# Latent attention: the value products of two query blocks in one group, turned probabilities in a buffer of their own for each head and block

## The chip, the cores and the metric

The kernel runs on one core of one Trainium2 chip. The metric is the device time of one execution in microseconds. The profile is of one execution of its own.

## What is computed

Two transformer blocks in a row on a sequence of 512 tokens of width 1024: the first with a chunkwise mLSTM and a sparse attention, the second with an SSD scan, a latent attention and a gated feed-forward part. The change lies in the latent attention of the second block, 16 heads with causal softmax over blocks of 128 queries:

```python
def blocked_causal_attention(q, k, v):          # q, k: 96 wide, v: 64 wide, 16 heads
    ...
    def one_block(i):
        start = i * ATTN_Q_BLOCK                # 128 queries
        qb = lax.dynamic_slice_in_dim(q, start, ATTN_Q_BLOCK, axis=1)
        s = jnp.einsum('bqhd,bkhd->bhqk', qb, k).astype(jnp.float32) * scale
        qpos = start + jnp.arange(ATTN_Q_BLOCK)
        s = jnp.where(qpos[:, None] >= key_pos[None, :], s, -jnp.inf)
        p = jax.nn.softmax(s, axis=-1).astype(v.dtype)
        return jnp.einsum('bhqk,bkhd->bqhd', p, v)
```

Its output goes through `w_mla_proj`. Beside it the gates (`gates + gate_b`, 2048 columns of the input projection) are computed, which scale the outputs of the scan and of the attention.

## The kernel before, in words

Every engine has its own program, written out by hand, and they meet through counting semaphores. Dense products take their weights in chunks of eight 128x128 tiles: SP loads a chunk into a ring of four, ScalarE writes its high part (`w_hi`, line 1476), GpSimd the rest (`w_lo`, line 651), and TensorE does three products of 512 columns for each tile (lines 791 to 793: high x high, high x low, low x high). `make_plan` counts chunks, semaphore values and the bank of each dense tile; it decides nothing about the order within the latent attention.

The latent attention is a loop over `heads`: 64 steps n, one for each head and block of queries, as pairs of heads p = 0 to 7. The eight steps of a pair are its iterations i = 0 to 7: block ti = i // 2, head s = i % 2 of the pair. In each iteration TensorE does, in this order:

- the logits of step n + 3 (`head_logits`, line 1332), 128 queries by (ti + 1) x 128 keys, into bank 3, 4 or 5. The query operand is 96 rows deep for the even head of a pair, 128 for the odd one;
- in iteration 0 the projections of the next pair's keys and first queries (lines 1280 to 1282 and 791 to 793), in iteration 4 `key_spread` (line 1318), which spreads the roots of the next pair's keys;
- two gate products (`mix_gate`, lines 791 to 793), in the last pair one;
- in iteration 1 the second queries, and in 1 and 2 the sums of squares of queries and keys (lines 1300 and 1308, results 1 and 2 columns wide);
- the transposes of step n's probabilities (`head_turn`, line 1341), ti + 1 of them, into bank 6;
- after an even n, from n = 2 on, the value products of two steps back (`pair_values`, line 1353). Call k does block ti = k % 4 of pair k // 4, both heads: for each of the ti + 1 key blocks one product for each head, 64 columns wide in weights, into the halves of bank 7. The profile has two records for each of these products.

So the value products of block 0 stand in iteration 2, block 1 in 4, block 2 in 6, and block 3 in iteration 0 of the next pair; the last call stands behind the loop.

ScalarE does the exponentials of step n + 2 (`head_probs`) and then copies bank 6 into `turned_x` (`head_turned`, line 2046), a ring of four buffers of 512 columns, so from n = 4 on it waits until the call that read the buffer has ended (`x_sum`). VectorE scales the probabilities of step n + 1 (`head_scaled`, line 2848), takes the maximum of step n + 3 (`head_max`, line 2839), in iterations 0 and 2 turns the new queries (`query_features`), in 3 finds the roots (`head_roots`, lines 2806 to 2821) and in 4 scales the keys (`head_keys`, line 2828). In iteration 1 it copies bank 7 to `o_raw` (line 2902), after the previous pair's last call, and counts `x_out`; the next pair's first call waits for that. Behind the loop TensorE goes on with the output projection, whose operand k = 7 is read from bank 7 by ScalarE and VectorE after the last call.

```python
            def head_turn(n):
                h, ti = heads[n]
                pe.wait_ge(x_scaled, n + 1)
                if n:
                    pe.wait_ge(x_turned_out, n)
```

Of the kernel before, what the change touches and what calls it, by code (L numbers as in the profile page):

```python
# [15 lines left out]
P = 128  # L16
S = 512
NT = S // P
# [14 lines left out]
XH, QK, NOPE, ROPE, VD = 16, 96, 64, 32, 64  # L33
# [187 lines left out]
def build(nc, a, out):  # L221
# [4 lines left out]
    with ctx:  # L226
        base = (nc.sbuf_base + 63) // 64 * 64

        def at(name, kb, shape, dt=F32):
            return nc.alloc_sbuf_tensor_at(name, shape, dt, offset=base + int(kb * 1024))  # L230
# [4 lines left out]
        bank = [ctx.enter_context(nc.psum_tensor(f"bank{i}", [P, 512], F32)) for i in range(8)]  # L235
# [236 lines left out]
        v_tok = at("v_tok", 104, [P, NT, XH * VD])  # L472
        o_raw = at("o_raw", 120, [P, KD, S])
        probs_x = at("probs_x", 186, [P, 4, S])
        turned_x = at("turned_x", 194, [P, 4, S])
        gm = at("gm", 170, [P, KD, S])
        q_s = at("q_s", 56, [P, 4, S])
        k_s = at("k_s", 64, [P, 4, S])
# [51 lines left out]
        heads = [(2 * p + s, ti) for p in range(XH // 2) for ti in range(NT) for s in range(2)]  # L530
# [61 lines left out]
        x_turned_out = sem("x_turned_out")  # L592
        x_sum = sem("x_sum")
# [53 lines left out]
        def _(pool):  # L647
# [38 lines left out]
            def bias_and_mask(u):  # L686
                p, ti = units[u]
                W = (ti + 1) * P
                for s in range(2):
# [3 lines left out]
                    if u >= 2:  # L693
                        pool.wait_ge(da_max, 2 * u + s - 3)
                    pool.tensor_tensor(biased[:, (2 * u + s) % 4, 0:W], hank[:, h % 4, 0:W][:, ::-1],
                                       chosen[:, ti, 0:W], ALU.add).then_inc(da_bias, 1)

# [28 lines left out]
        def _(pe):  # L726
# [146 lines left out]
            for j in range(2):  # L873
                mm = pe.matmul(bank[6 + j][0:AH, 0:w], rel[:, :], buckets[:, j * w:(j + 1) * w], start=True, stop=True)
# [6 lines left out]
            for ti in range(1, NT):  # L881
                mm = pe.transpose(bank[5][:, (ti - 1) * n_iw:ti * n_iw], small[0:n_iw, ti * P:(ti + 1) * P],
                                  ident[0:n_iw, 0:n_iw])
# [7 lines left out]
            n = 0  # L891
# [3 lines left out]
            for ti in range(1, NT):  # L895
                for h in range(IH):
                    if n >= 4:
                        pe.wait_ge(idx_relu, n - 3)
                    r = slice(64 * (h % 2), 64 * (h % 2) + 64)
                    W = (ti + 1) * P  # L900
                    pe.matmul(bank[4 + n % 4][:, 0:W], iq[r, h // 2, ti * P:W], ik[r, 0:W],
                              start=True, stop=True).then_inc(idx_dot, 1)
# [56 lines left out]
            for ti in range(NT):  # L959
                mm = pe.transpose(bank[5][:, ti * MH:(ti + 1) * MH], r_a[:, ti * P:(ti + 1) * P], ident[0:MH, 0:MH])  # L960
# [7 lines left out]
            for u in range(len(units)):  # L968
                t, k = st["mem_qk"][u // 2], KD // 2 * (u % 2)
# [23 lines left out]
            for h in range(MH):  # L993
# [17 lines left out]
                for v in range(2):  # L1011
                    if v:
# [5 lines left out]
                                  stop=True).then_inc(ml_sums, 1)  # L1018
                    for j in range(NT):
                        mm = pe.matmul(bank[6 + v][:, j * P:S], mem_v[:, j, h * MV + v * P:h * MV + (v + 1) * P],  # L1020
                                       e_t(h, j), start=(j == 0), stop=(j == NT - 1))
# [39 lines left out]
            for k in range(4):  # L1061
                if k >= 2:
                    pe.wait_ge(sq_ready, n_sq[0] + 1)
                for c in range(NT):
                    mm = pe.matmul(bank[4][:, NT * (k % 2) + c:NT * (k % 2) + c + 1], sq_f[:, k, c * P:(c + 1) * P],
                                   ones[:, 0:1], start=(k + c == 0), stop=(k + c == 3 + NT - 1))
# [12 lines left out]
            for t in st["ssd_c"]:  # L1079
                column_tile(t, of_u2)  # L1080
                if t is st["ssd_c"][2]:
# [4 lines left out]
                              stop=True).then_inc(ends_spread, 1)  # L1086
# [5 lines left out]
            for c in range(NT):  # L1092
                for i, r in enumerate((r_dte, r_dt)):
                    k = SSD_H * (2 * c + i)
                    mm = pe.transpose(bank[5][:, k:k + SSD_H], r[:, c * P:(c + 1) * P], ident[0:SSD_H, 0:SSD_H])
# [80 lines left out]
            for g in range(SSD_G):  # L1176
# [39 lines left out]
                for q in range(4):  # L1216
                    p = 4 * g + q
# [14 lines left out]
                    for c in range(NT):  # L1232
                        for h in (2 * p, 2 * p + 1):
                            r, f = slice(64 * (h % 2), 64 * (h % 2) + 64), (h % 8) * SSD_P
                            mm = pe.matmul(bank[6][r, c * P:(c + 1) * P], x_tok[:, c, f:f + SSD_P],  # L1235
                                           weight(h)[:, c * P:(c + 1) * P], start=True, stop=True)
# [3 lines left out]
                    for c in range(1, NT):  # L1240
                        mm = pe.matmul(bank[7][:, c * P:(c + 1) * P], states[:, c - 1, q * P:(q + 1) * P],  # L1241
                                       c_t[:, g, c * P:(c + 1) * P], start=True, stop=True)
# [98 lines left out]
                    mm = pe.transpose(bank[6][:, j * P:(j + 1) * P], probs_x[:, n % 4, j * P:(j + 1) * P], ident[:, :])  # L1341
                mm.then_inc(x_turn, 1)

            def pair_values(k):

                p, ti = divmod(k, NT)
                pe.wait_ge(x_turned_out, 2 * k + 2)
                if p and ti == 0:
                    pe.wait_ge(x_out, p)
                for j in range(ti + 1):  # L1350
                    for s in range(2):
                        h = 2 * p + s
                        mm = pe.matmul(bank[7][64 * s:64 * s + 64, ti * P:(ti + 1) * P],  # L1353
                                       v_tok[:, j, h * VD:(h + 1) * VD],
                                       turned_x[:, (2 * k + s) % 4, j * P:(j + 1) * P], start=(j == 0), stop=(j == ti))
                mm.then_inc(x_sum, 1)

            def of_kn(k):
# [29 lines left out]
            for n, (h, ti) in enumerate(heads):  # L1388
                p, i = divmod(n, 8)
                more = 2 * p + 2 < XH  # L1390
                if n + 3 < len(heads):
                    head_logits(n + 3)
                if more and i == 0:
                    project_keys(p + 1)
                    project_query(2 * p + 2)
                if more and i == 4:
                    key_spread(p + 1)
                last = n + 1 == len(heads)
                if more:
                    column_tile(st["mix_gate"][2 * p + 1 + i // 4], of_u2, part=(i % 4 * 2, i % 4 * 2 + 2))  # L1400
                elif not last:
                    column_tile(st["mix_gate"][2 * p + 1], of_u2, part=(i, i + 1))
                if more and i == 1:
                    project_query(2 * p + 3)
                    query_sums(2 * p + 2)
                if more and i == 2:
                    key_sums(p + 1)
                    query_sums(2 * p + 3)
                head_turn(n)
                if last:  # L1410
                    column_tile(st["mix_gate"][2 * p + 1], of_u2, part=(i, i + 1))
                if n and n % 2 == 0:
                    pair_values(n // 2 - 1)
            pair_values(len(heads) // 2 - 1)


            column_tiles(st["mla_out"], lambda k: (o_hi[k][:, :], o_lo[k][:, :]), n_lo["o"] - KD, pair=True)
# [19 lines left out]
            with pe.Fori(2, UP_LOOPS) as g:  # L1437
                for j in range(4):
# [4 lines left out]
                    for k in range(KD):  # L1443
# [4 lines left out]
                        mm = pe.matmul(bank[j][:, :], lo, xh, start=False, stop=(k == KD - 1))  # L1448
# [5 lines left out]
        def _(act):  # L1454
# [140 lines left out]
            n = 0  # L1595
            for ti in range(1, NT):
                W = (ti + 1) * P
# [441 lines left out]
                               scale=-1.0, accum_out=x_cols[:, 2, n:n + 1]).then_inc(x_probs, 1)  # L2039

            def head_turned(n):
                W = (heads[n][1] + 1) * P
                act.wait_ge(x_turn, n + 1)
                if n >= 4:
                    act.wait_ge(x_sum, n // 2 - 1)
                act.copy(turned_x[:, n % 4, 0:W], bank[6][:, 0:W]).then_inc(x_turned_out, 1)  # L2046

            def values_out(half):
                rows_out(st["v"][4 * half:4 * half + 4], lambda i: v_tok[:, i, half * S:(half + 1) * S])
# [16 lines left out]
            for n, (h, ti) in enumerate(heads):  # L2066
                p, i = divmod(n, 8)
# [24 lines left out]
            mix_gate(XH - 1)  # L2092
            for i in range(4, KD - 1):
                act.activation(o_hi[i][:, :], o_raw[:, i, :], ACT.Copy).then_inc(hi_ready, 1)
            act.wait_ge(x_sum, len(heads) // 2)
            act.activation(o_hi[KD - 1][:, :], bank[7][:, :], ACT.Copy).then_inc(hi_ready, 1)
            after(st["mix_gate"][XH - 1])
            act.dma_start(r_back[:, :], r_dram).then_inc(h_back, 16)
# [91 lines left out]
        def _(dve):  # L2190
# [118 lines left out]
            n = 0  # L2309
            for ti in range(1, NT):  # L2310
                W = (ti + 1) * P
# [42 lines left out]
            for ti in range(1, NT):  # L2354
                W = (ti + 1) * P
# [161 lines left out]
            for h in range(MH):  # L2517
                dve.wait_ge(ml_decay, h + 1)
                for j in range(NT):
                    n = NT * h + j  # L2520
# [185 lines left out]
            for g in range(SSD_G):  # L2706
# [9 lines left out]
                for c in (1, 2):  # L2716
# [3 lines left out]
                    for e in range(8):  # L2720
                        f, h = slice(e * SSD_P, (e + 1) * SSD_P), (c - 1) * SSD_H + 8 * g + e
# [167 lines left out]
            for n, (h, ti) in enumerate(heads):  # L2889
                p, i = divmod(n, 8)  # L2890
                more = 2 * p + 2 < XH
                if more and i == 4:
                    head_keys(2 * p + 2)
                if n + 1 < len(heads):
                    head_scaled(n + 1)
                if more and i == 3:
                    head_roots(p + 1)
                if n + 3 < len(heads):
                    head_max(n + 3)
                if p and i == 1:  # L2900
                    dve.wait_ge(x_sum, NT * p)
                    dve.tensor_copy(o_raw[:, p - 1, :], bank[7][:, :]).then_inc(x_out, 1)
                if more:
                    if i == 0:
                        query_features(2 * p + 2, 0)
                        query_features(2 * p + 2, 1)
                    if i == 2:
                        query_features(2 * p + 3, 0)
                        query_features(2 * p + 3, 1)
                    if i == 4:  # L2910
                        head_keys(2 * p + 3)
                if i == 5 and 2 * p < KD:
                    gate_used(2 * p)
                if i == 6 and 2 * p + 1 < KD:
                    gate_used(2 * p + 1)
                if not more and 4 <= i < 8:
                    low(o_raw[:, i - 4, :], o_hi[i - 4][:, :], o_lo[i - 4][:, :])
            dve.wait_ge(gates_used, KD)
            for i in range(4, KD - 1):
                low(o_raw[:, i, :], o_hi[i][:, :], o_lo[i][:, :])  # L2920
            dve.wait_ge(x_sum, len(heads) // 2)
            low(bank[7][:, :], o_hi[KD - 1][:, :], o_lo[KD - 1][:, :])


# [240 lines left out]
```

## Time and profile before

| | us |
|---|---|
| median of three runs | 1629.5 |
| lowest and highest | 1629.44, 1630.66 |
| the profiled execution | 1630.62 |
| its span, first to last instruction | 1628.8 |
| TensorE busy | 1609.4 |
| VectorE busy | 1042.0 |
| ScalarE busy | 742.2 |
| GpSimd busy | 657.6 |
| mean granted clock of TensorE, share of full | 0.995 |

The span is split by engine; busy times overlap, and an engine that is idle costs nothing unless another waits for it. A matmul's busy time contains its passage through the array, so the times of neighbours overlap: what one costs is read from start to start. In the chain of waits each piece has only the time that it adds.

### The profile page before, as it was taken

What the parts mean: (1) busy time and instruction counts of PE and PEld (TensorE: products, weight loads), DVE (VectorE), ACT (ScalarE), POOL (GpSimd) and SP (SyncE); (2) the same over time, 40 slices, a digit from 0 to 9 for tenths busy, and PEclk for the clock granted to TensorE, in tenths of its full rate; (3) what the DMA queues carried; (4) which work ended last, traced back from release to release, by engine and by line L of the source; (5) the groups of instructions that cost most, each with busy time, mean ns of one, the idle gap of its engine ahead of it and who ended that gap; (6) DMA issues with size and microseconds to landing.
All of it is one profiled execution on the core that took longest, in us unless ns stands there. A gap on an engine that the chain in (4) does not pass through costs nothing.

```text
span 1628.8 us, 22387 instructions
## 1 busy us (share of the span) xinstructions
PE 1609.4 (99%) x7908; PEld 1273.9 (78%) x7927; DVE 1042.0 (64%) x1662; ACT 742.2 (46%) x1287; POOL 657.6 (40%) x307
## 2 busy tenths in 40 slices
PE   7999999999999999999999999999999999999999
PEld 6688777777888888777788877777688888888887
DVE  6699686677346877767775177777676765565100
ACT  5423465565255655555543244444534444443210
POOL 4344653232544344344454332122244344444442
PEclk9999999999999999999999999999999999999999
DMA  6243221223333243211123221121233233233331
GB/s 211 79 117 103 79 85 59 65 63 132 95 112 91 65 158 119 65 52 53 52 78 91 80 77 52 53 66 52 91 111 91 78 106 100 91 102 93 101 95 60
DMA packets 40370, 143.40 MB, mean 88 GB/s; under 512 B 4500, under 2 KB 5172, under 8 KB 39900
## 3 DMA queue, kind: packets, MB, share of 16 engines
q1 hardware_dynamic: 37600, 131.96, 26.3%
q10 hardware_dynamic: 2684, 10.27, 1.9%
q8 instruction: 57, 0.93, 0.2%
q14 instruction: 29, 0.24, 0.0%
HBM read 137.63 MB, written 4.58 MB: 87 GB/s over the span
## 4 chain that ended last, share of the span: by engine, by line
PE 84%; issue 9%; DVE 3%; POOL 2%; ACT 1%; DMA 0%; POOLq 0%; SPq 0%; DVEq 0%; ACTq 0%
PE bank L791 18%; PE bank L793 18%; PE bank L792 18%; PE bank L1448 4%; PE bank L1447 4%; PE bank L1446 4%; PE bank L1332 2%; POOL w_lo L651 2%; PE bank L842 1%; PE bank L844 1%; PE bank L843 1%; PE bank L1353 1%; PE bank L1341 1%; PE bank L1235 1%; PE bank L1241 1%
## 5 line engine op out<-in xcount | busy, mean ns | idle before, releaser
L651 POOL TENSOR_TENSOR w_lo<-w_raw,w_hi 128x1024 fp32r<-128x1024 f32 x241 | 589.8, 2450 | 935.2 <-ACT w_hi L1476 797.9
L791 PE MATMUL bank<-u_hi,w_hi 128*128 128x512 f32 x768 | 327.0, 426 | 1.4 <-ACT gm L2031 0.8
L1476 ACT ACTIVATE w_hi<-w_raw 128x1024 fp32r<-128x1024 f32 x197 | 207.3, 1056 | 209.9 <-PE bank L793 169.3
L793 PE MATMUL bank<-u_hi,w_lo 128*128 128x512 f32 x768 | 302.4, 394 | 0.0
L792 PE MATMUL bank<-u_lo,w_hi 128*128 128x512 f32 x768 | 301.9, 393 | 0.0
L791 PEld LDWEIGHTS bank<-u_hi,w_hi 128*128 128x128 f32 x768 | 145.4, 189 | 42.6 <-issue 10.8
L793 PEld LDWEIGHTS bank<-u_hi,w_lo 128*128 128x128 f32 x768 | 145.5, 189 | 32.1
L792 PEld LDWEIGHTS bank<-u_lo,w_hi 128*128 128x128 f32 x768 | 145.9, 190 | 31.1 <-issue 3.2
L1446 PE MATMUL bank<-u_hi,w_hi 128*128 128x512 f32 x288 | 112.0, 389 | 0.0
L1447 PE MATMUL bank<-u_lo,w_hi 128*128 128x512 f32 x288 | 112.0, 389 | 0.0
L1448 PE MATMUL bank<-u_hi,w_lo 128*128 128x512 f32 x288 | 112.0, 389 | 0.0
L3023 DVE TENSOR_TENSOR h_res<-h_res,bank 128x512 f32<-128x512 f32 x8 | 5.5, 688 | 107.1 <-PE bank L793 107.1
L2046 ACT COPY turned_x<-bank 128x128 f32<-128x128 f32 (+3 forms) x64 | 27.1, 424 | 96.1 <-PE bank L1341 96.0
L791 PE MATMUL bank<-act_hi,w_hi 128*128 128x512 f32 x176 | 68.5, 389 | 0.0
L792 PE MATMUL bank<-act_lo,w_hi 128*128 128x512 f32 x176 | 68.5, 389 | 0.0
L793 PE MATMUL bank<-act_hi,w_lo 128*128 128x512 f32 x176 | 68.5, 389 | 0.0
L2608 DVE SCALAR_TENSOR_TENSOR taps<-bank,vecs,taps 128x511 f32<-128x511 f32 (+2 forms) x72 | 53.9, 748 | 21.7 <-ACT taps L1883 20.0
L1447 PEld LDWEIGHTS bank<-u_lo,w_hi 128*128 128x128 f32 x288 | 54.1, 188 | 11.3
L1446 PEld LDWEIGHTS bank<-u_hi,w_hi 128*128 128x128 f32 x288 | 54.1, 188 | 11.2
L1448 PEld LDWEIGHTS bank<-u_hi,w_lo 128*128 128x128 f32 x288 | 54.1, 188 | 11.1
L2979 DVE SCALAR_TENSOR_TENSOR ffn_g<-bank,vecs,ffn_g 128x511 f32<-128x511 f32 x22 | 16.5, 749 | 55.2 <-ACT ffn_g L2116 55.2
L791 PE MATMUL bank<-y_hi,w_hi 128*128 128x512 f32 x128 | 50.8, 397 | 0.0
(480 smaller groups left out, 3422.6 us busy)
## 6 DMA issues: line engine op xcount, KB each, us to landing
w_raw<-weights SPq DMA_DIRECT2D x243, 512.0 KB, 3.5
xt<-x_t SPq DMA_DIRECT2D x8, 256.0 KB, 6.4
hank<-bias_dram ACTq DMA_DIRECT2D x8, 256.0 KB, 4.1
xt<-x_t ACTq DMA_DIRECT2D x1, 2048.0 KB, 8.8
h_dram<-h_res ACTq DMA_DIRECT2D x1, 2048.0 KB, 7.7
h_res<-h_dram ACTq DMA_DIRECT2D x1, 2048.0 KB, 7.5
out<-h_res SPq DMA_DIRECT2D x8, 256.0 KB
p_val<-p_t ACTq DMA_DIRECT2D x1, 512.0 KB, 11.0
```

Source lines behind the costliest of these rows:

```text
L651: pool.tensor_tensor(w_lo[:, j, :], w_raw[:, j, :], w_hi[:, j, :].bitcast(F32), ALU.subtract).then_inc(w_lo_ready, 1)
L791: pe.matmul(o, hi, xh, start=(i == 0), stop=False)
L792: pe.matmul(o, hi, xl, start=False, stop=False)
L793: mm = pe.matmul(o, lo, xh, start=False, stop=(i == n - 1))
L1332: pe.matmul(bank[3 + n % 3][:, 0:W], q_s[r, h % 4, ti * P:W], k_s[r, h % 4, 0:W], start=True, stop=True).then_inc(x_logits, 1)
L1446: pe.matmul(bank[j][:, :], hi, xh, start=(k == 0), stop=False)
L1447: pe.matmul(bank[j][:, :], hi, xl, start=False, stop=False)
L1448: mm = pe.matmul(bank[j][:, :], lo, xh, start=False, stop=(k == KD - 1))
L1476: act.activation(w_hi[:, c % RING, :], w_raw[:, c % RING, :], ACT.Copy).then_inc(w_hi_ready, 1)
L2046: act.copy(turned_x[:, n % 4, 0:W], bank[6][:, 0:W]).then_inc(x_turned_out, 1)
L2608: ins = dve.scalar_tensor_tensor(acc[:, back:S], b[:, 0:S - back], w(n - 1 - back), acc[:, back:S], ALU.mult, ALU.add)
L2979: step(dve.scalar_tensor_tensor(acc[:, 1:S], b[:, 0:S - 1], up_vec("ffn_conv_w", 12 * g + (3 * j + 1)), acc[:, 1:S], ALU.mult, ALU.add), n)
```

## The change

`turned_x` becomes eight buffers, one for each head of the pair and each block, of (ti + 1) x 128 columns, at free places. A call of `pair_values` does two blocks, 0 and 1 or 2 and 3, and is made after n = 4, 8, 12, ... and once behind the loop. Its semaphore `x_sum` counts once for each call, so all values waited for are changed. ScalarE waits from n = 8 on, for the call that read the same buffer a pair ago. All lines behind the declaration move down by one.

```diff
-        turned_x = at("turned_x", 194, [P, 4, S])
+        turned_x = [[at(f"turned_x{s}{ti}", kb, [P, (ti + 1) * P]) for ti, kb in enumerate(kbs)]
+                    for s, kbs in enumerate(((49.5, 201, 198, 194), (55.5, 48.5, 199.5, 196)))]
...
-            def pair_values(k):
+            def pair_values(p, half):
 
-                p, ti = divmod(k, NT)
-                pe.wait_ge(x_turned_out, 2 * k + 2)
-                if p and ti == 0:
+                pe.wait_ge(x_turned_out, 8 * p + 4 * half + 4)
+                if p and not half:
                     pe.wait_ge(x_out, p)
-                for j in range(ti + 1):
-                    for s in range(2):
-                        h = 2 * p + s
-                        mm = pe.matmul(bank[7][64 * s:64 * s + 64, ti * P:(ti + 1) * P],
-                                       v_tok[:, j, h * VD:(h + 1) * VD],
-                                       turned_x[:, (2 * k + s) % 4, j * P:(j + 1) * P], start=(j == 0), stop=(j == ti))
+                for ti in (2 * half, 2 * half + 1):
+                    for j in range(ti + 1):
+                        for s in range(2):
+                            h = 2 * p + s
+                            mm = pe.matmul(bank[7][64 * s:64 * s + 64, ti * P:(ti + 1) * P],
+                                           v_tok[:, j, h * VD:(h + 1) * VD], turned_x[s][ti][:, j * P:(j + 1) * P],
+                                           start=(j == 0), stop=(j == ti))
                 mm.then_inc(x_sum, 1)
...
-                if n and n % 2 == 0:
-                    pair_values(n // 2 - 1)
-            pair_values(len(heads) // 2 - 1)
+                if n and n % 4 == 0:
+                    pair_values((n - 4) // 8, (n - 4) // 4 % 2)
+            pair_values(XH // 2 - 1, 1)
...
             def head_turned(n):
-                W = (heads[n][1] + 1) * P
+                h, ti = heads[n]
                 act.wait_ge(x_turn, n + 1)
-                if n >= 4:
-                    act.wait_ge(x_sum, n // 2 - 1)
-                act.copy(turned_x[:, n % 4, 0:W], bank[6][:, 0:W]).then_inc(x_turned_out, 1)
+                if n >= 8:
+                    act.wait_ge(x_sum, n // 4 - 1)
+                act.copy(turned_x[h % 2][ti][:, :], bank[6][:, 0:(ti + 1) * P]).then_inc(x_turned_out, 1)
...
-                    dve.wait_ge(x_sum, NT * p)
+                    dve.wait_ge(x_sum, 2 * p)
```

Two waits behind the loop, `x_sum` at 32, become 16 in the same way.

TensorE in iteration 2 of the first pair, between the sums of squares and the gate products. L1353 is a value product, L1341 a transpose, L1332 the logits. Before:

```order
L1308 MATMUL bank<-in_half,sq_k 128x2 x4
L1300 MATMUL bank<-ones,sq_q 128x1 x4
L1341 MATMUL bank<-squares_f,probs_x 128x128 x2
L1353 MATMUL bank<-turned_x,v_tok 64x128 x2
L1332 MATMUL bank<-k_s,q_s 128x512
L791 MATMUL bank<-u_hi,w_hi 128x512
```

Changed, where the same lines are one higher:

```order
L1309 MATMUL bank<-in_half,sq_k 128x2 x4
L1301 MATMUL bank<-ones,sq_q 128x1 x4
L1342 MATMUL bank<-squares_f,probs_x 128x128 x2
L1333 MATMUL bank<-k_s,q_s 128x512
L792 MATMUL bank<-u_hi,w_hi 128x512
```

The two value products of block 0 are gone from here. The same holds for the six of block 2 in iteration 6.

TensorE in iteration 4 of the first pair, before:

```order
L1341 MATMUL bank<-squares_f,probs_x 128x128 x3
L1353 MATMUL bank<-turned_x,v_tok 64x128 x4
L1332 MATMUL bank<-k_s,q_s 128x128
L791 MATMUL bank<-u_hi,w_hi 128x512
L792 MATMUL bank<-u_lo,w_hi 128x512
```

Changed, with the buffers of block 0 (182 and 186) and of block 1 (183 and 187):

```order
L1342 MATMUL bank<-squares_f,probs_x 128x128 x3
L1354 MATMUL bank<-turned_x_182,v_tok 64x128
L1354 MATMUL bank<-turned_x_186,v_tok 64x128
L1354 MATMUL bank<-turned_x_183,v_tok 64x128
L1354 MATMUL bank<-turned_x_187,v_tok 64x128
L1354 MATMUL bank<-turned_x_183,v_tok 64x128
L1354 MATMUL bank<-turned_x_187,v_tok 64x128
L1333 MATMUL bank<-k_s,q_s 128x128
L792 MATMUL bank<-u_hi,w_hi 128x512
```

The group has six products where it had four. The one of iteration 0 has fourteen where it had eight.

TensorE at the end of the last pair, iterations 6 and 7 and the last group, before:

```order
L1341 MATMUL bank<-squares_f,probs_x 128x128 x4
L1353 MATMUL bank<-turned_x,v_tok 64x128 x6
L1341 MATMUL bank<-squares_f,probs_x 128x128 x4
L791 MATMUL bank<-u_hi,w_hi 128x512
L792 MATMUL bank<-u_lo,w_hi 128x512
L793 MATMUL bank<-u_hi,w_lo 128x512
L1353 MATMUL bank<-turned_x,v_tok 64x128 x8
```

Changed:

```order
L1342 MATMUL bank<-squares_f,probs_x 128x128 x8
L792 MATMUL bank<-u_hi,w_hi 128x512
L793 MATMUL bank<-u_lo,w_hi 128x512
L794 MATMUL bank<-u_hi,w_lo 128x512
L1354 MATMUL bank<-turned_x_184,v_tok 64x128
L1354 MATMUL bank<-turned_x_188,v_tok 64x128
```

The two rounds of four transposes stand next to each other, and the last group begins with block 2 and has fourteen products.

## Rows read from the trace of the kernel before

**Rows 1.** The page: TensorE's busy time, and the chain by engine.
```profile
PE 1609.4 (99%) x7908; PEld 1273.9 (78%) x7927; DVE 1042.0 (64%) x1662; ACT 742.2 (46%) x1287; POOL 657.6 (40%) x307
...
PE 84%; issue 9%; DVE 3%; POOL 2%; ACT 1%; DMA 0%; POOLq 0%; SPq 0%; DVEq 0%; ACTq 0%
```

**Rows 2.** Stretches: length, busy by engine (PE, PEld, DVE, ACT, POOL), clock, DMA, GB/s.
```profile
982.00:1010.00 28.00, 27.89 (x178) 21.32 (x177) 23.29 (x58) 13.47 (x32) 7.18 (x3) 1.00 0.18 57
1010.00:1037.00 27.00, 26.89 (x164) 20.00 (x163) 20.98 (x50) 12.73 (x31) 7.17 (x3) 0.94 0.16 44
```

**Rows 3.** Timeline of TensorE, last pair, iterations 0 to 3 (start, us, instruction).
```profile
1160.97 0.27 PE L1341 MATMUL bank<-squares_f,probs_x 128*128 128x128 f32 x1
...
1162.65 0.69 PE L791 MATMUL bank<-u_hi,w_hi 128*128 128x512 f32 x1
...
1163.63 0.27 PE L1341 MATMUL bank<-squares_f,probs_x 128*128 128x128 f32 x1
...
1164.10 0.69 PE L791 MATMUL bank<-u_hi,w_hi 128*128 128x512 f32 x1
...
1165.08 0.38 PE L1341 MATMUL bank<-squares_f,probs_x 128*128 128x128 f32 x2
...
1166.33 0.80 PE L791 MATMUL bank<-u_hi,w_hi 128*128 128x512 f32 x1
...
1167.43 0.38 PE L1341 MATMUL bank<-squares_f,probs_x 128*128 128x128 f32 x2
...
1168.11 0.79 PE L791 MATMUL bank<-u_hi,w_hi 128*128 128x512 f32 x1
```

**Rows 4.** The chain's pieces of value products (start, us; x counts records).
```profile
984.24 1.02 PE bank L1353 x16
...
1000.81 0.59 PE bank L1353 x8
...
1005.74 0.81 PE bank L1353 x12
...
1012.97 1.03 PE bank L1353 x16
...
1043.32 1.02 PE bank L1353 x16
```

**Rows 5.** Waits, 954 to 1176 us: who for whom, us, times, longest.
```profile
DVE q_s L2790 <- ACT sq_q L2013: 14.7, 7, 2.2
DVE k_s L2828 <- PE bank L1318: 14.1, 7, 2.5
...
PEld bank L1353 <- issue: 6.0, 31, 0.3
...
PEld bank L1332 <- issue: 4.3, 25, 0.2
...
PEld bank L1341 <- DVE probs_x L2848: 2.6, 7, 0.4
```

**Rows 6.** The chain, transposes of iterations 6 and 7 of a pair.
```profile
1005.14 0.60 PE bank L1341 x4
...
1008.57 0.44 PE bank L1341 x4
```

**Rows 7.** Timeline of VectorE, iteration 3 of the sixth pair.
```profile
1116.28 0.17 DVE L2819 SCALAR_TENSOR_TENSOR r_qk<-root_t,r_qk 128x16 f32<-128x16 f32 x1
```

**Rows 8.** Timeline of TensorE, iteration 4 of the sixth pair.
```profile
1117.18 1.09 PE L1318 MATMUL bank<-squares_f,r_qk 128*64 128x128 f32 x16
```

**Rows 9.** Stretches of half a microsecond, third pair.
```profile
1021.50:1022.00 0.50, 0.50 (x6) 0.50 (x6) 0.46 (x2) 0.00 (x0) 0.00 (x0) 1.00 0.00 0
...
1023.50:1024.00 0.50, 0.50 (x3) 0.34 (x1) 0.43 (x4) 0.04 (x1) 0.00 (x0) 0.50 0.00 0
```

**Rows 10.** Timeline of ScalarE, last pair, iteration 6.
```profile
1172.83 0.59 ACT L2046 COPY turned_x<-bank 128x512 f32<-128x512 f32 x1 [0.28 <-PE bank L1341]
```

**Rows 11.** Timeline of TensorE, last pair, iteration 7.
```profile
1173.56 0.63 PE L1341 MATMUL bank<-squares_f,probs_x 128*128 128x128 f32 x4
```

More of the change, by code:

```diff
@@ L2094, in _ @@
                 act.activation(o_hi[i][:, :], o_raw[:, i, :], ACT.Copy).then_inc(hi_ready, 1)
-            act.wait_ge(x_sum, len(heads) // 2)
+            act.wait_ge(x_sum, XH)
             act.activation(o_hi[KD - 1][:, :], bank[7][:, :], ACT.Copy).then_inc(hi_ready, 1)
@@ L2920, in _ @@
                 low(o_raw[:, i, :], o_hi[i][:, :], o_lo[i][:, :])
-            dve.wait_ge(x_sum, len(heads) // 2)
+            dve.wait_ge(x_sum, XH)
             low(bank[7][:, :], o_hi[KD - 1][:, :], o_lo[KD - 1][:, :])
```

## Prediction

> **What bounds the kernel now.** I read the page first. TensorE is busy for 99% of the span, and 84% of the chain that ended last is TensorE's own work [rows 1]. So a microsecond counts only if it leaves TensorE's stream, and a change to ScalarE or VectorE counts only if TensorE waits for it. The change touches the latent attention, which lies at 954 to 1176 us. The table by stretch shows TensorE busy for the whole of a 28 us stretch there, while VectorE is busy for 23.29 or 20.98 us of it and ScalarE for 13 [rows 2]. The same table shows a granted clock of 0.94 in five of the eight stretches and 1.00 in the other three. So two things are to be looked for: what a group of value products costs TensorE beyond its columns, and what makes the clock fall.
>
> **What a group costs.** In the last pair of heads, TensorE's timeline has iterations with a group beside iterations without one, with the same transposes and logits. Iteration 0 (with the 16 records of the previous pair's fourth block) takes from 1160.97 to 1162.65, 1.68 us from its transpose to the next gate product; iteration 1 takes from 1163.63 to 1164.10, 0.47 us [rows 3]. The group costs 1.21 us. Iterations 2 and 3 give 1.25 and 0.68 us [rows 3], so a group of 4 records costs 0.57. In the chain the pieces of 8, 12 and 16 records last 0.59, 0.81 and 1.02 us [rows 4], which is (1.02 - 0.59) / 8 = 0.054 us for a record. Taken off, 1.21 - 16 x 0.054 = 0.35 and 0.57 - 4 x 0.054 = 0.35 are left: **a fixed 0.35 us for each group, whatever its length**. The waits show where it sits: the weight load that opens a group stood idle 31 times, 6.0 us in all, and that of the logits behind a group 25 times, 4.3 us in all, both put down to issue and so to no semaphore [rows 5]. About 0.17 us on the way into the 64-column products and about 0.17 on the way out. Inside a group the weights change with every product and the pieces still grow by 0.054 a record, so I charge nothing where block ti is followed by ti + 1.
>
> **The sum.** The 160 products (320 records), their operands and their order within a block stay. Only the places change: 32 groups become 16, of 12 and 28 records.
>
> 1. A pair but the last: the 4-record group of iteration 2 goes (-0.57), that of iteration 4 grows by 4 records (+0.22), the 12-record group of iteration 6 goes (-12 x 0.054 - 0.35 = -1.00), that of the next iteration 0 grows by 12 (+0.65). Together -0.70 us, for seven pairs **-4.9 us**.
> 2. The last pair has one gate product (three matmuls) for cover in an iteration, not two. Its third group stood between the seventh and the eighth transposes. Without it the eighth must wait until ScalarE has copied the seventh out of bank 6: that copy starts at 1172.83 and lasts 0.59, to 1173.42 [rows 10], and the transposes now start at 1173.56 [rows 11], so they gain 0.1 and not 1.00. The final group has to wait for the last copy as it does now, and has 28 records where it had 16 (+0.65). With -0.57 and +0.22 as above, and 0.1 for a shorter wait ahead of the seventh transposes: **+0.1 us**.
> 3. In iteration 6 TensorE waits for VectorE's scaling: 7 waits, 2.6 us of the weight load's time [rows 5]. On the chain four transposes last 0.60 there against 0.44 in iteration 7 [rows 6], so 0.16 us is open in each pair. TensorE comes to this place 0.22 us later than now, counted from iteration 4, from which the released work counts too. The wait goes: 7 x 0.16 = **-1.1 us** (ends: 0, and all of it).
> 4. The new late partner is the spread of the keys' roots in iteration 4 (line 1318). VectorE's last step for it starts at 1116.28 and lasts 0.17, to 1116.45 [rows 7]; TensorE uses it at 1117.18 [rows 8]. Of these 0.73 us the removed group takes 0.57, leaving 0.16; VectorE's own chain is pushed by the longer group of iteration 0 as TensorE is. I take **+0.3 us** over all pairs (ends: 0, and 7 x 0.57 = 4.0 if nothing of the slack is real).
> 5. The waits that the diff rewrites. ScalarE's wait ahead of a copy asks for a group issued at least four transposes earlier, nothing in the list of waits waits for a group now, VectorE's copy of bank 7 in iteration 1 included, and TensorE's wait for eight copies is met by the wait of the transposes ahead of it. DMA, POOL and SP issue what they did. Zero for all. The cover of that copy is the iteration between it and the group; were it gone, the copy would come up to 0.65 us later in a pair and push line 1318, which lies inside the upper end of point 4.
>
> **The clock.** The falls are the term that no subtraction settles. In half-microsecond stretches the clock is 1.00 at 1021.50 and 0.50 at 1023.50, and TensorE is busy 0.50 of 0.50 us in both [rows 9]. What it did before the fall was the sums of squares (16 records of 1 or 2 columns), two transposes and the 4-record group. A fall is the 1.2 GHz level; all five in the profile sit at this place of a pair, in five of seven pairs. Its price is in the distance between 16-record groups: 1012.97 - 984.24 = 28.73 us without a fall, 1043.32 - 1012.97 = 30.35 with one [rows 4], so 1.6 us. The change takes the sparse group, fixed cost and all, out of the stretch ahead of the fall and puts logits and gate products there, and it shortens the distance between pairs, so the falls will meet other pairs. Both point to fewer; I take four instead of five, **-1.6 us**. The ends are none (-8.0) and seven (+3.2).
> The Trainium skill (TensorE: Matmul & The Clock Gate, "Why this matters for your kernels") says that the clock goes to the low level after gaps in which TensorE is idle. The trace disagrees: no gap stands ahead of the fall at 1023. By that page the falls would be none of this stage's business and the term would be 0, and the sum would come to 1625.0.
>
> Sum: -4.9 + 0.1 - 1.1 + 0.3 - 1.6 = -7.2 us against the profiled execution's 1630.62 (span 1628.8): 1623.4. The three runs are 1629.44, 1629.5 and 1630.66; the profiled one is with the highest, 1.1 over the median, near the price of one fall. If the median runs have one fall fewer, part of my fourth term is already in them. I put half of that in: **1622.9 us** as the median.
>
> **The rivals.**
> - *The freed time becomes waits* (VectorE or ScalarE sets the pace of a pair). For: VectorE is busy for 23.29 of 28 us [rows 2], and point 4 leaves 0.16 us. Against: its long waits are for ScalarE's squares of the queries (14.7 us in 7) and for line 1318 itself (14.1 us in 7) [rows 5], and both of these follow TensorE. Price: 4.0 of the 4.9 and the 1.1 come back, 1630.6 - 7.2 + 5.1 = 1628.5; with no gain on the clock 1630.1. Chance 0.12, no change.
> - *The clock holds*: none or one fall. 1630.6 - 5.6 - 6.4 or - 8.0 = 1617.0 to 1618.6. The stretch before the fall was only just thin enough, as the two pairs without a fall say. Chance 0.12, faster.
> - *Falls in all seven pairs*: 1630.6 - 5.6 + 3.2 = 1628.2. What stays ahead of the fall is columns of 1 and 2 and transposes. The Trainium skill (the same page, "Part 4: PE-mode transpose") says that a transpose does not count as busy for the clock as a matmul does; by it, taking products away next to transposes makes the stretch thinner, and this is the case that it gives. No row separates transposes from the one-column records. Chance 0.06, no change.
> - *A second fall in a pair* (the other side). The group of iteration 0 becomes 28 x 0.054 + 0.35 = 1.9 us of 64-column products behind a transpose, as long as the sparse stretch of iterations 1 and 2. If the clock answers to that, each pair gets a fall there: with the five old ones 1630.6 - 5.6 + 8 x 1.6 = 1637.8. It turns the sum from the fourth new fall on (5.6 / 1.6 = 3.5). Against: the 16-record groups and the 16 records of line 1318, 1.0 us each, are never followed by a fall. Chance 0.04, slower.
> - *The fixed cost is not shared*: 0.35 us also where a block follows another within a group. Then only points 3 and 4 and the clock are left, 1630.6 - 1.1 + 0.3 - 1.6 = 1628.2. Against: 0.054 a record holds from 8 to 16. Chance 0.03, no change.
>
> **How the numbers follow.** My forecast has 0.63: points 1 to 4 with three to five falls, 1620.5 to 1626. The range over all cases reaches into the clock that holds, down to 1619, and the pairs that wait up to 1627.5. A measurement of this kernel can tell 0.2% (3.3 us) from no change, so faster means under 1626.2: 0.63 + 0.12 and a share of the waiting case give 0.78; same has 0.18 with the three cases near 1628; slower 0.04.
>
> **What would show it.** Right: TensorE's records of the value products still 320, but 16 entries whose weight load stands idle for issue, with about 3 us in place of 6.0; pieces of 12 and 28 records lasting about 0.81 and 1.67 us; 28.0 us between the large groups of pairs without a fall; four transposes in iteration 6 at 0.44; falls counted in the table by stretch. Wrong: an idle TensorE ahead of line 1319 (new numbering) for VectorE's roots, pairs still 28.7 us apart, or stretches at 0.50 behind the 28-record group.

## The result, and the profile after

The changed kernel takes 1617.65 us (median of five runs, 1617.49 to 1618.28), the kernel before, beside it, 1629.5 (1627.7 to 1632.43): ratio 0.9929, 95% interval 0.9916 to 0.9942. It is 0.7% faster, 1.35 us under the low end of the range. The profiled executions stand 1630.62 against 1617.49, 13.13 us apart.

The page and the table by stretch, in the columns of [rows 1] and [rows 2]:

```profile
PE 1595.4 (99%) x7908; PEld 1269.6 (79%) x7927; DVE 1039.4 (64%) x1662; ACT 742.2 (46%) x1287; POOL 660.4 (41%) x307
...
PE 84%; issue 9%; DVE 3%; POOL 2%; ACT 2%; DMA 0%; POOLq 0%; DVEq 0%; ACTq 0%
```

```profile
982.00:1010.00 28.00, 27.89 (x187) 22.07 (x185) 23.37 (x60) 14.29 (x35) 7.19 (x3) 1.00 0.20 58
1010.00:1037.00 27.00, 26.89 (x169) 21.14 (x165) 22.44 (x57) 13.30 (x32) 7.17 (x3) 1.00 0.19 59
```

TensorE is as full as it was and has the same 7908 records. The clock is 1.00 in these two stretches, and in all others of the latent attention: of the five falls of before none is left.

The chain of the changed kernel in the third and the fourth pair, to be read beside [rows 4] and [rows 6]:

```profile
1009.25 1.68 PE bank L1354 x28
...
1025.92 0.81 PE bank L1354 x12
...
1030.48 0.44 PE bank L1342 x4
...
1032.73 0.44 PE bank L1342 x4
...
1037.17 1.68 PE bank L1354 x28
```

A group of 12 records takes 0.81 us as before, one of 28 takes 1.68 (28 x 0.054 + 0.17 for the entry; the exit is booked on the logits behind it). The large groups are 1037.17 - 1009.25 = 27.92 us apart, where a pair without a fall took 28.73. The transposes of iteration 6 (1030.48) last 0.44 like those of iteration 7. The waits from 954 to 1166 us, beside [rows 5]:

```profile
ACT turned_x L2047 <- PE bank L1342: 83.7, 50, 4.4
...
PEld bank L1319 <- DVE r_qk L2820: 5.3, 7, 0.8
...
PEld bank L1354 <- issue: 3.3, 15, 0.3
PEld bank L1333 <- issue: 2.4, 14, 0.2
```

Entries that stand idle for issue have gone from 31 to 15 and from 6.0 to 3.3 us, exits from 25 to 14. The weight load of line 1319, which spreads the roots, waits for VectorE's roots in all seven pairs; before, the list has this wait in two (1.5 us in all) and puts five to issue. Whether TensorE itself waits there is for its timeline and VectorE's (sixth pair, as in [rows 7] and [rows 8]) to say:

```profile
1106.12 0.17 DVE L2820 SCALAR_TENSOR_TENSOR r_qk<-root_t,r_qk 128x16 f32<-128x16 f32 x1
```

```profile
1105.51 1.02 PE L1333 MATMUL bank<-k_s,q_s 128*128 128x512 f32 x2
1106.46 1.09 PE L1319 MATMUL bank<-squares_f,r_qk 128*64 128x128 f32 x16
```

It does not. The roots are ready at 1106.29, the products begin at 1106.46, which is 0.95 us behind the logits; before the change it was 0.96 (1116.22 to 1117.18). Of 0.73 us of slack 0.17 are left.

The end of the last pair, TensorE's timeline:

```profile
1158.38 0.63 PE L1342 MATMUL bank<-squares_f,probs_x 128*128 128x128 f32 x4
1159.78 0.63 PE L1342 MATMUL bank<-squares_f,probs_x 128*128 128x128 f32 x4 [0.77 <-ACT turned_x L2047]
...
1161.08 1.75 PE L1354 MATMUL bank<-turned_x,v_tok 128*64 128x128 f32 x28
1162.76 0.50 PE L813 MATMUL bank<-o_hi,w_hi 128*128 128x512 f32 x1
```

The eighth transposes wait 0.77 us for ScalarE's copy of the seventh, and the last group has 28 records behind them. From the seventh transposes to the output projection it is 1162.76 - 1158.38 = 4.38 us; before it was 1175.89 - 1172.16 = 3.73.

### The profile page after: what moved, and what is told of

Read it like the earlier page. It is cut to its first block, busy times and chain, and to the rows that moved or that the text cites. A ratio compares the mean times of both kernels' runs of the same rounds, so it can differ in the third digit from the quotient of the medians.

```text
span 1615.7 us, 22383 instructions
## 1 busy us (share of the span) xinstructions
PE 1595.4 (99%) x7908; PEld 1269.6 (79%) x7927; DVE 1039.4 (64%) x1662; ACT 742.2 (46%) x1287; POOL 660.4 (41%) x307
## 4 chain that ended last, share of the span: by engine, by line
PE 84%; issue 9%; DVE 3%; POOL 2%; ACT 2%; DMA 0%; POOLq 0%; DVEq 0%; ACTq 0%
PE bank L792 18%; PE bank L794 18%; PE bank L793 18%; PE bank L1447 4%; PE bank L1448 4%; PE bank L1449 4%; POOL w_lo L652 2%; PE bank L1333 2%; PE bank L844 1%; PE bank L843 1%; PE bank L845 1%; PE bank L1354 1%; PE bank L1342 1%; PE bank L1236 1%; PE bank L1242 1%
```

## The experiments

The traces leave one question: why no fall is left. Theory A: the clock falls when the short group stands right behind the sums of squares, and there it is gone. Theory B: the falls go with the number of groups or the distance between pairs, wherever the groups stand. The rest is to put a price on the groups and on what they covered.

Every kernel is the changed one with the table of groups written out, one entry (iteration, blocks) for each call, and with the semaphore values taken from it. Iteration 8 is iteration 0 of the next pair. Four of them compute some results more than once, to the same values.

In the profiles of the experiments the lines stand two or three further down: value products at L1356 or L1357, transposes at L1344 or L1345.

**Are the buffers worth anything by themselves?**

```diff
+        value_groups = [(8 * p + at_i, p, blocks) for p in range(XH // 2)
+                        for at_i, blocks in ((2, (0,)), (4, (1,)), (6, (2,)), (8, (3,)))]
```

> The eight buffers of the change with the groups of before: 32 of them, block 0 in iteration 2, 1 in 4, 2 in 6, 3 in iteration 0 of the next pair. My theory (only the places of the products count, ScalarE and VectorE never waited for a group): the time and the spread of the kernel before, ratio 0.999 to 1.001, 3 to 5 falls. Rival (the four buffers held ScalarE back, or the new addresses matter): 1 to 3 us faster.

1629.28 us (12 runs, 1625.93 to 1631.23) beside 1627.83 for the kernel before (23 runs); ratio 1.0003, interval 0.9995 to 1.0012. The profile has four falls. The buffers by themselves do nothing that can be measured; all of the gain is in where the products stand.

**Which of the two merged groups stops the falls?** One kernel takes blocks 0 and 1 apart, one blocks 2 and 3. Both have 24 groups.

```diff
-                        for at_i, blocks in ((2, (0,)), (4, (1,)), (6, (2,)), (8, (3,)))]
+                        for at_i, blocks in ((2, (0,)), (4, (1,)), (8, (2, 3)))]
```

> The changed kernel with blocks 0 and 1 apart again (block 0 in iteration 2 behind the sums of squares, block 1 in iteration 4), blocks 2 and 3 still together: 24 groups. Theory A (the sparse 4-record group behind the sums of squares is what lets the clock fall): eight entries more give 8 x 0.35 = 2.8 us, 1620.4, and the falls come back, 3 to 7 of them at 1.6 us, 1625 to 1632. Theory B (the falls go with the number of groups or with the distance between pairs, wherever the groups stand): half of the groups are still gone, so 0 to 2 falls, 1620 to 1624.

```diff
-                        for at_i, blocks in ((2, (0,)), (4, (1,)), (6, (2,)), (8, (3,)))]
+                        for at_i, blocks in ((4, (0, 1)), (6, (2,)), (8, (3,)))]
```

> The changed kernel with blocks 2 and 3 apart again (block 2 in iteration 6, block 3 in iteration 0 of the next pair), blocks 0 and 1 still together: 24 groups as well. Theory A: no falls, since nothing stands behind the sums of squares; 2.8 us for eight entries, less some 0.4 because the seventh and eighth transposes of the last pair are apart again, 1619.5 to 1620.5. Theory B: as many falls as in the kernel with the first two blocks apart, within one or two of it.

With the first two apart: 1627.4 us (10 runs, 1625.63 to 1629.2), ratio to before 0.9993 (0.9983 to 1.0002), no gain that can be measured. With the last two apart: 1619.18 (4 runs, 1619.04 to 1619.3), ratio 0.9945 (0.9928 to 0.9962); that is 0.3 us under the low end of what was expected. The same number of groups, 8.2 us apart. The same two stretches of the two profiles, the first two apart:

```profile
982.00:1010.00 28.00, 28.00 (x173) 21.52 (x172) 22.50 (x58) 12.96 (x32) 7.16 (x3) 0.94 0.18 57
1010.00:1037.00 27.00, 26.89 (x175) 20.78 (x174) 22.70 (x56) 13.00 (x32) 7.17 (x3) 1.00 0.19 59
```

and the last two apart:

```profile
982.00:1010.00 28.00, 27.89 (x180) 21.78 (x178) 23.13 (x59) 13.94 (x34) 7.19 (x3) 1.00 0.19 58
1010.00:1037.00 27.00, 26.89 (x176) 20.93 (x175) 23.16 (x58) 13.34 (x33) 7.17 (x3) 1.00 0.20 59
```

0.94 in the first is one of its three falls, at 994, 1052 and 1110 us; the second has none in any stretch. The number of groups is out as a cause: the falls come with the one group behind the sums of squares. The distance between pairs is left to the next run.

**The clock without the merging.** All four blocks apart, but block 0 one iteration later.

```diff
-                        for at_i, blocks in ((2, (0,)), (4, (1,)), (6, (2,)), (8, (3,)))]
+                        for at_i, blocks in ((3, (0,)), (4, (1,)), (6, (2,)), (8, (3,)))]
```

> All four blocks apart, 32 groups as before the change, but block 0 stands in iteration 3 and not in 2, one iteration behind the sums of squares. Theory A: no falls with the whole fixed cost of 32 groups, 1629.5 to 1632 less 6 to 8 for the falls, 1622 to 1624. Theory B: falls as before the change, 1628 to 1632.

1621.73 us (1621.61 to 1622.04), ratio 0.9963 (0.9949 to 0.9977), 0.3 us under the low end of what was expected, clock 1.00 in every stretch of the latent attention. Two of these stretches:

```profile
982.00:1010.00 28.00, 28.00 (x179) 21.43 (x178) 22.98 (x58) 13.61 (x34) 7.19 (x3) 1.00 0.18 58
1010.00:1037.00 27.00, 27.00 (x174) 20.65 (x173) 23.18 (x58) 13.45 (x33) 7.16 (x3) 1.00 0.19 59
```

Its waits show that the entries are all there:

```profile
PEld bank L1356 <- issue: 6.1, 31, 0.3
PEld bank L1321 <- DVE r_qk L2825: 5.3, 7, 0.8
PEld bank L1335 <- issue: 4.5, 26, 0.2
...
PEld bank L1344 <- DVE probs_x L2854: 2.9, 7, 0.4
```

31 entries with 6.1 us, as before, and 7 waits for the scaling. The pairs are 1011.17 - 982.60 = 28.57 us apart, within 0.16 of the 28.73 of before, and none has a fall: theory B is out for the distance too. The profiled executions are 1630.62 - 1621.7 = 8.9 us apart, 8.0 of them five falls. The other 0.9 is no part of the clock. It has a source that my sum did not have: behind line 1318 TensorE waited for ScalarE, which frees the bank of a gate product when it has written `gm`. First the kernel before, then this one:

```profile
PEld bank L791 <- ACT gm L2031: 3.2, 7, 1.2
```

```profile
PEld bank L794 <- ACT gm L2037: 1.2, 1, 1.2
```

In the second pair the gate product of the kernel before begins 1.21 us after the start of line 1318's products (997.62 to 998.83), that of this one 1.02 after it (995.99 to 997.01); the scaling takes some 0.05 of the difference back. The changed kernel still has that wait (994.83 to 996.04, again 1.21 us). What is left to it, 1621.73 - 1617.65 = 4.1 us, is that of the groups and of what they cover.

**What else at this place brings the falls?** First, columns of 2 added to the changed kernel at the place of the removed group, 8 records and then 4.

```diff
-                for ti in range(NT):
+                for ti in list(range(NT)) * (2 if p else 1):        # or: + ([2, 3] if p else [])
                     mm = pe.matmul(bank[2][:, 2 * (NT + ti):2 * (NT + ti) + 2], sq_k[:, ti * P:(ti + 1) * P],
                                    in_half[:, :], start=True, stop=True)
```

> The changed kernel with the sums of squares of the keys done twice in seven pairs: 8 more records of 2 columns, 0.79 us, at the place ahead of the transposes of iteration 2. Leaving aside the clock 1617.6 + 7 x 0.79 = 1623.1. Theory A in the form that any thin stretch counts (a share of time without columns): the falls come back, 4 to 7 of them, 1629 to 1634. If only the 64-column group does it: none, 1623.

> The changed kernel with half of the keys' sums of squares done twice in seven pairs: 4 records of 2 columns more, 0.39 us, about the 0.35 us that the removed group spent on its entry and exit. Without falls 1617.65 + 7 x 0.39 = 1620.4. If 0.35 us without columns, of whatever kind, is what makes the difference: falls as before the change, 3 to 5 of them, 1625 to 1628.5. If the removed group did it by something else that two more thin products don't bring (the change of the array's form, the 64-column weights): none, 1620.4.

8 records: 1631.62 us (10 runs, 1631.31 to 1633.22), five falls in the profile. 4 records: 1626.43 (12 runs, 1625.15 to 1628.11), four falls. Of the first:

```profile
982.00:1010.00 28.00, 27.89 (x179) 22.02 (x178) 22.63 (x58) 12.64 (x31) 7.16 (x3) 0.94 0.18 57
1010.00:1037.00 27.00, 26.96 (x172) 21.26 (x171) 20.38 (x47) 12.03 (x30) 7.16 (x3) 0.94 0.14 42
```

Of the second:

```profile
982.00:1010.00 28.00, 27.89 (x183) 22.14 (x182) 23.30 (x58) 14.13 (x34) 7.19 (x3) 1.00 0.17 57
1010.00:1037.00 27.00, 27.00 (x171) 21.17 (x170) 21.62 (x51) 12.51 (x30) 7.16 (x3) 0.94 0.18 56
```

Less 1.6 us for each fall, the profiled executions (1631.38 and 1626.66) come to 1623.4 and 1620.3, against 1623.1 and 1620.4 worked out. TensorE is busy all the time in the added records; 0.39 us of columns 2 wide bring the falls back where 0.35 us of entry and exit, with 0.22 of products, had been taken away.

Next, work with full columns at the same place: block 0's products four times over, and the transposes of iteration 2 five times over.

```diff
-                    for j in range(ti + 1):
+                    for j in list(range(ti + 1)) * (1 if ti else 4):
                         for s in range(2):
```

> Block 0 back in iteration 2 as in the kernel with blocks 0 and 1 apart, but with its products done four times over: 16 records behind the sums of squares where that kernel has 4, 0.65 us of 64-column products more at the same place, with the same one entry and one exit. Without falls 1617.65 + 2.8 + 8 x 0.65 = 1625.6. Theory A1 (what is thin is the 0.35 us of entry and exit; the products themselves work as hard as others): not more falls than with 4 records, 0 to 3, 1625.6 to 1630. Theory A2 (products of 64 columns are thin themselves): more falls than with 4 records, 5 to 7, 1633 to 1637.

```diff
-                for j in range(ti + 1):
+                for j in list(range(ti + 1)) * (5 if n % 8 == 2 and n < 56 else 1):
                     mm = pe.transpose(bank[6][:, j * P:(j + 1) * P], probs_x[:, n % 4, j * P:(j + 1) * P], ident[:, :])
```

> The changed kernel with the two transposes of iteration 2 done five times over in seven pairs: 8 transposes more, 0.11 us each, 0.87 us behind the sums of squares, about as long as the 0.79 us of 2-column records that brought the falls back. Without falls 1617.65 + 7 x 0.87 = 1623.7. If transposes work as hard as other products for the clock: no falls, 1623.7. If they do not count (the rule of the Trainium skill's page on TensorE): 4 to 7 falls as with the doubled sums, 1630 to 1635.

The longer group: 1626.67 us (10 runs, nine at 1626.37 to 1627.12; one took 3257.76, twice the time, and is not explained), no fall in the profile. It does 5.2 us more work than the kernel with 4 records there and is not slower: its ratio to the kernel before is 0.9984 (0.9973 to 0.9995) against 0.9993 (0.9983 to 1.0002), which does not separate the two. The place in the chain of each kernel, first that with 4 records, then that with 16:

```profile
992.44 0.37 PE bank L1356 x4
```

```profile
992.66 1.02 PE bank L1356 x16
```

Its time is 1.1 us over the 1625.6 worked out. The trace shows where they are: with block 1 by itself in iteration 4 that group has 8 records and not 12, and the transposes of iteration 6 wait for VectorE's scaling as before the change, 0.60 us against 0.44, which is 7 x 0.16 = 1.1 us:

```profile
1004.66 0.60 PE bank L1344 x4
```

The repeated transposes: 1623.76 us (7 runs, 1623.65 to 1623.98), no fall, where I had 1623.7:

```profile
992.29 1.15 PE bank L1344 x10
```

A stretch of each, the longer group first:

```profile
1010.00:1037.00 27.00, 26.89 (x184) 20.91 (x183) 22.60 (x56) 12.91 (x31) 7.15 (x3) 1.00 0.19 59
```

```profile
1010.00:1037.00 27.00, 26.89 (x181) 21.38 (x180) 23.32 (x58) 13.22 (x32) 7.17 (x3) 1.00 0.20 59
```

So 0.87 us of transposes behind the sums of squares leave the clock up, and 0.79 us of columns 2 wide bring five falls. Both kernels have the sums of squares whole. What brought falls at this place was the short group, of whose 0.57 us 0.35 are entry and exit, and columns 2 wide; transposes and a group of 16 records did not. Why the clock tells these apart no run shows.

**Two versions to do better.** Only the last pair changed, and one group a pair for the first seven.

```diff
-                        for at_i, blocks in ((4, (0, 1)), (8, (2, 3)))]
+                        for at_i, blocks in
+                        (((4, (0, 1)), (8, (2, 3))) if p + 1 < XH // 2 else ((4, (0, 1)), (6, (2,)), (8, (3,))))]
```

> The changed kernel, but with blocks 2 and 3 apart in the last pair alone, so that block 2's products stand between the seventh and the eighth transposes again. From the two traces: the last pair takes 4.38 us from the seventh transposes to its end in the changed kernel and 3.73 before, so 0.65 us less, 1617.0. Rival: the last copy of the seventh block is not what the eighth transposes wait for, and 0.35 us for one entry more is added, 1618.0.

1617.09 us (1616.7 to 1617.17), ratio 0.9928 (0.9914 to 0.9941). In its timeline block 2's products fill the time until the copy is done:

```profile
1158.51 0.63 PE L1345 MATMUL bank<-squares_f,probs_x 128*128 128x128 f32 x4
1159.07 0.88 PE L1357 MATMUL bank<-turned_x,v_tok 128*64 128x128 f32 x12
1159.91 0.63 PE L1345 MATMUL bank<-squares_f,probs_x 128*128 128x128 f32 x4
...
1161.21 1.09 PE L1357 MATMUL bank<-turned_x,v_tok 128*64 128x128 f32 x16
1162.24 0.50 PE L816 MATMUL bank<-o_hi,w_hi 128*128 128x512 f32 x1
```

3.73 us as before the change. It is the fastest of all, by 0.56 us in the medians, as worked out; the two kernels were timed on different chips, and their ratios to the kernel before do not separate them.

```diff
-                        for at_i, blocks in ((4, (0, 1)), (8, (2, 3)))]
+                        for at_i, blocks in
+                        (((8, (0, 1, 2, 3)),) if p + 1 < XH // 2 else ((4, (0, 1)), (6, (2,)), (8, (3,))))]
```

> One group of all four blocks, 40 records, in iteration 0 of the next pair for the first seven pairs, the last pair as in the kernel with only that pair split. Seven entries fewer. Theory A, entries only: 1617.0 - 7 x 0.35 = 1614.5. Rival: the group in iteration 4 covered VectorE's scaling ahead of the seventh transposes, which waited 0.16 us with 8 records there; without any group the wait is 0.16 + 0.79 = 0.95 us in each pair, and a pair changes by -1.00 + 0.65 + 0.95 = +0.60: 1621.

1621.1 us (1621.06 to 1621.15), ratio 0.9953 (0.9939 to 0.9966), the rival's number: four us more than the version before it with seven entries fewer. TensorE's timeline in iterations 5 and 6 of a pair:

```profile
1000.83 0.49 PE L1336 MATMUL bank<-k_s,q_s 128*128 128x128 f32 x2 [0.27 <-DVE k_s L2836]
...
1002.93 0.66 PE L1345 MATMUL bank<-squares_f,probs_x 128*128 128x128 f32 x4 [0.22 <-DVE probs_x L2855]
```

The size was right and its place only half: the time lost sits ahead of the transposes and, one iteration earlier, ahead of the next pair's logits, whose keys VectorE scales in iteration 4. The group there covered both.

## Why the prediction was wrong, step by step

**The step that failed is the fourth term of the sum, the clock: "I take four instead of five, -1.6 us".** It measured five falls less and none left, 5 x 1.6 = 8.0 us of the 13.13 between the profiles. The mechanism and its place were the ones named, and the price of a fall within 0.2 us (distances between 16-record groups with a fall are 30.14 to 30.35, so 1.4 to 1.6 more); the number of falls was not. The rows do not give how close to the edge the stretch was. What they had was a hint in that direction that I weighed too low: two of seven pairs held although they contain the same products, so the content was near the edge. The rival of the clock that holds, 1617.0 to 1618.6, is what came, and I had given it 0.12. The range ended at 1619, above both numbers of this rival, though the text said that it reached into it.

The runs of the kernel before say the same. Four sets of them (medians 1629.5, 1627.73, 1629.31, 1627.83) lie in heaps near 1626.0, 1627.7, 1629.2, 1630.7 and 1632.4: steps of a fall. The profiled execution with its five falls is in the heap at 1630.7, so the heaps are two to six falls over a floor of 1622.6. The three runs given ahead of the prediction already stood in two heaps; I read that rightly as one fall's difference, but the spread itself was the sign that the outcome hangs on little. The changed kernel and the six of the experiments without a fall stay within 0.8 us each, leaving aside the one run at twice the time.

The other steps:

1. *0.35 us for each group, whatever its length, charged once for two blocks.* Right. 31 entries became 15, a pair became 28.73 - 27.92 = 0.81 us shorter, where 0.70 + 0.16 less a little for the roots, 0.82, had been worked out. The rival that the cost is not shared is out: 28 records in 1.68 us.
2. *The last pair, +0.1.* The wait of the eighth transposes came where it was put. From the start of the group in iteration 0 to the output projection it is 15.61 us against 14.65, so 0.96 longer; without the 0.65 of that group 0.3, not 0.1.
3. *The wait for the scaling in iteration 6, -1.1.* Right: 0.60 became 0.44. In the four kernels whose group of iteration 4 has 8 records again the same piece lasts 0.60 to 0.65, so it is the 12-record group that covers the wait.
4. *The roots, +0.3.* The slack was worked out as 0.16 and measured 0.17; TensorE did not wait, so 0.
5. *Nothing else waits for a group.* Right; the kernel with the buffers alone shows it.

Points 1 to 4 gave 5.6 us, the profiles give 13.13 - 8.0 = 5.1, or some 0.3 more with the falls at their own prices. The rivals with falls in all pairs or a second fall in a pair are out: behind 28 records of 64 columns, and behind 40, the clock stays at 1.00. The rule that had supported one of them (the Trainium skill, TensorE: Matmul & The Clock Gate, "Part 4: PE-mode transpose", a transpose does not count as busy as a matmul does) is not borne out here: ten transposes in a row, 1.15 us, kept the clock at 1.00. The same page of the Trainium skill ("Why this matters for your kernels") names idle gaps of TensorE as what lowers the clock. The falls here are not of that kind: in the half-microsecond stretches from 1016 to 1027 us TensorE was busy 0.50 of 0.50 us in each, and the clock fell at 1023.

## What to carry to other kernels

Count what a short group of narrow products costs beyond its columns before asking who waits for whom: here 0.35 us for each way into the 64-column products and back, the same for 4 records and for 28. Where the granted clock falls while TensorE is busy, look at what TensorE did just before, and try moving a short group away from there by one iteration: that alone was worth 6.0 us here in the medians, some 0.9 of them from a wait that it covered, and the merging 4.1 more. A group taken away was also cover: ask at each place what TensorE will wait for next, since the step from two groups to one lost 4 us.

## What the runs showed of the hardware that I had not expected

- The clock went to 0.50 with TensorE busy 0.50 of 0.50 us, behind 16 records of 1 and 2 columns, and 0.35 to 0.39 us of entry and exit or of such records more or less decided between none and three to five falls in seven pairs.
- The number of falls differs from execution to execution of one kernel, and with it the time in steps of 1.6 us: the kernel before ran at 1626.0 to 1632.4 on the same inputs.
- Work added could take falls away: with 16 records in the place of 4, 5.2 us of work more, the three falls of the profile became none and the kernel was not slower (1626.67 against 1627.4 us).
